# A decoder layer in split float32: fifteen places for high halves, and two projections and norms by pieces

### What is the reference?

```python
s = jnp.einsum('bshd,bmhd->bhsm', q, k) * (MEM_HEAD_DIM ** -0.5)      # 4 heads, 256 memory rows
p = jax.nn.softmax(s, axis=-1)
o = jnp.einsum('bhsm,bmhd->bshd', p, v).reshape(B, S, D_MODEL)
x = layer_norm(DN_ALPHA * x + o @ w_mem_o, ln2_g, ln2_b)
f = x @ w_ffn_in                                                      # 1024 -> 2 x 2816
ff = (jax.nn.silu(f[..., :FFN_HIDDEN]) * f[..., FFN_HIDDEN:]) @ w_ffn_out
x = layer_norm(DN_ALPHA * x + ff, ln3_g, ln3_b)
```

### Which lines change?

The ring of high halves gets 15 places: the 6 of `w_hi`, 2 where `gated` and the split queries lay, 3 where the gates lay, and 4 of the 12 places on the memory keys. The last two sets were raw places before, so the second half of the stream has 24 raw places, 7 fewer than before. The high halves are split up to 9 chunks ahead in the feed-forward (4 before), and the high and low splits of `mem_o` and of the first `ffn_in` chunks are moved ahead of the memory attention's small steps. `mem_o` and the down projection go into three PSUM banks (512, 256 and 256 columns), and their last three chunks are finished piece by piece. The second and third norm, and the turn of x2, go by quarters of 256 columns. The first four chunks of the feed-forward begin with all their high-by-high matmuls, before the low parts of the turned quarters are there. A shortened diff:

```diff
-RING, LEAD = 6, 4
+RING, LEAD, LEAD_FFN = 6, 4, 9
...
-                                  range(RAW + RAW_WINDOW, FIRST_MEM)),
-    ("mem_v", 4): (AT["mem_v", 4] + FIRST_MEM, ON_MEM_KEYS),
-    ("mem_v", KT - 1): (AT["mem_v", KT - 1] + FIRST_MEM + len(ON_MEM_KEYS),
+                                  range(RAW + RAW_WINDOW, RAW + RAW_WINDOW + RAW_HEADS)),
+    ("mem_v", KT - 1): (AT["mem_v", KT - 1] + RAW + RAW_WINDOW + RAW_HEADS,
...
-def lead(name, k, ahead=LEAD):
+HI_SPARE, HI_GATES = 2, RAW_GATES
+HI_FREED = {AT["ret_o", 6]: range(RING, RING + HI_SPARE),
+            AT["mem_q", 0]: range(RING + HI_SPARE, RING + HI_SPARE + HI_GATES),
+            AT["mem_o", 5]: range(RING + HI_SPARE + HI_GATES, RING + HI_SPARE + HI_GATES + len(ON_MEM_KEYS))}
+HI_SLOT, HI_BEFORE = {}, {}
+order, last_user = [*range(RING)], {}
+for i in RING_ITEMS:
+    order = [*HI_FREED.get(i, ()), *order]
+    slot = order.pop(0)
+    order.append(slot)
+    HI_SLOT[i], HI_BEFORE[i] = slot, last_user.get(slot)
+    last_user[slot] = i
+def lead(name, k, ahead=None):
+    if ahead is None:
+        ahead = LEAD_FFN if name.startswith("ffn") else LEAD
...
-WARM_START, WARM_NORM, WARM_TURN = 9, 14, 4
+WARM_START, WARM_NORM, WARM_TURN = 9, 8, 1
...
+def quarter(n):
+    return slice(n * HALF // 2, (n + 1) * HALF // 2)
+PIECES = (half(0), quarter(2), quarter(3))
+MEM_O_BANKS, DOWN_BANKS = (2, 3, 7), (6, 7, 5)
...
-            return w_hi[:, RING_AT[i] % RING, 0:width(i)], raw_lo(i)
+            s = HI_SLOT[i]
+            for group in (w_hi, hi_spare, hi_gates):
+                if s < group.shape[1]:
+                    return group[:, s, 0:width(i)], raw_lo(i)
+                s -= group.shape[1]
+            return hi_mem[:, ON_MEM_KEYS[s] - FIRST_MEM, :], raw_lo(i)
...
+            if name == "x2":
+                return tuple(t[:, 2 * n:2 * n + 2, :] for t in (tb_hi, tb_lo))
...
-                 "hidden": 4 + n % 2, "mem_out": 6 + n % 2}.get(name, 6 + n)
-            return ps[:, b, 0:P * (group_tiles(n) if name == "hidden" else 2 if name == "mem_out" else 4)]
+                 "hidden": 4, "mem_out": 6, "x2": 4 + n}.get(name, 6 + n)
+            return ps[:, b, 0:P * (group_tiles(n) if name == "hidden" else 2 if name in ("mem_out", "x2") else 4)]
...
+            def onto_pieces(banks, l_hi, l_lo, hi, lo, start):
+                for b, cols in zip(banks, PIECES):
+                    x = triple(ps[:, b, 0:cols.stop - cols.start], l_hi, l_lo, hi[:, cols], lo[:, cols], start, False)
+                return x
+            def project_pieces(name, ks, banks, l_hi, l_lo):
+                for k in ks:
+                    hi, lo = chunk_hi(name, k), chunk_lo(name, k)
+                    onto_pieces(banks, l_hi[:, k, :], l_lo[:, k, :], hi, lo, k == 0).then_inc(ring_used, 1)
+            def finish_pieces(banks, terms):
+                for n, (b, cols) in enumerate(zip(banks, PIECES)):
+                    for l_hi, l_lo, name, k in terms:
+                        hi, lo = chunk_hi(name, k), chunk_lo(name, k)
+                        x = triple(ps[:, b, 0:cols.stop - cols.start], l_hi, l_lo, hi[:, cols], lo[:, cols], False,
+                                   k == terms[-1][3])
+                        if n == 2:
+                            x.then_inc(ring_used, 1)
+                    if n < 2:
+                        x.then_inc((first_half, third_quarter)[n], 1)
...
-                if h >= 2:
-                    wait_turn("mem_out", h - 2)
+                if h:
+                    wait_turn("mem_out", h - 1)
...
-                project("mem_o", range(2 * h, 2 * h + 2), 2, ta_hi, ta_lo)
+                project_pieces("mem_o", range(2 * h, min(2 * h + 2, KT - 3)), MEM_O_BANKS, ta_hi, ta_lo)
...
-            project("mem_o", range(2, 3), 2, ta_hi, ta_lo)
+            project_pieces("mem_o", range(2, 3), MEM_O_BANKS, ta_hi, ta_lo)
             turn_attended(2)
-            project("mem_o", range(3, 4), 2, ta_hi, ta_lo)
+            project_pieces("mem_o", range(3, 4), MEM_O_BANKS, ta_hi, ta_lo)
...
-            project("mem_o", range(6, KT), 2, ta_hi, ta_lo, first_bank_first=2)
+            finish_pieces(MEM_O_BANKS, [(ta_hi[:, k, :], ta_lo[:, k, :], "mem_o", k) for k in range(KT - 3, KT)])
             keep_warm(WARM_NORM, 0, ta_hi[:, 0, :], ta_hi[:, 0:4, :])
-            for n in range(2):
+            def turn_x2(n):
                 pe.wait_ge(ln_done, 3 + n)
-                turn("x2", n, x2[:, half(n)])
-                if n == 0:
-                    keep_warm(WARM_TURN, 0, ta_hi[:, 0, :], ta_hi[:, 0:4, :])
+                turn("x2", n, x2[:, quarter(n)], 2)
+            turn_x2(0)
+            keep_warm(WARM_TURN, 0, ta_hi[:, 0, :], ta_hi[:, 0:4, :])
+            turn_x2(1)
...
-                    for h in range(2):
-                        x = triple(ps[:, 6 + h, :], hT_hi[:, j % 2, k, :], hT_lo[:, j % 2, k, :], hi[:, half(h)],
-                                   lo[:, half(h)], j == 0 and k == 0, False)
-                    x.then_inc(ring_used, 1)
-            up(0, range(group_chunks(0)))
+                    onto_pieces(DOWN_BANKS, hT_hi[:, j % 2, k, :], hT_lo[:, j % 2, k, :], hi, lo, j == 0 and k == 0
+                                ).then_inc(ring_used, 1)
+            first = range(4)
+            for c in first:
+                hi = chunk_hi("ffn_in0", c)
+                pe.wait_ge(turn_hi, TURN_AT["x2", c // 2])
+                for h in range(2):
+                    mm(ps[:, h, :], tb_hi[:, c, :], hi[:, half(h)], start=c == 0)
+            for c in first:
+                hi, lo = parts(AT["ffn_in0", c])
+                wait_turn("x2", c // 2)
+                for h in range(2):
+                    x = mm(ps[:, h, :], tb_lo[:, c, :], hi[:, half(h)])
+                chunk_lo("ffn_in0", c)
+                for h in range(2):
+                    x = mm(ps[:, h, :], tb_hi[:, c, :], lo[:, half(h)])
+                x.then_inc(ring_used, 1)
+                if c < 2:
+                    turn_x2(c + 2)
+            up(0, range(4, group_chunks(0)))
...
-            down(FFN_GROUPS - 2, range(2, group_tiles(FFN_GROUPS - 2)))
-            j, n = FFN_GROUPS - 1, group_tiles(FFN_GROUPS - 1)
+            j, n = FFN_GROUPS - 1, group_tiles(FFN_GROUPS - 2)
+            down(j - 1, range(2, n - 1))
             wait_turn("hidden", j)
-            for h in range(2):
-                for k in range(n):
-                    hi, lo = chunk_hi(f"ffn_out{j}", k), chunk_lo(f"ffn_out{j}", k)
-                    x = triple(ps[:, 6 + h, :], hT_hi[:, j % 2, k, :], hT_lo[:, j % 2, k, :], hi[:, half(h)],
-                               lo[:, half(h)], False, k == n - 1)
-                    if h:
-                        x.then_inc(ring_used, 1)
-                    elif k == n - 1:
-                        x.then_inc(first_half, 1)
+            finish_pieces(DOWN_BANKS, [(hT_hi[:, g % 2, k, :], hT_lo[:, g % 2, k, :], f"ffn_out{g}", k)
+                                       for g, k in ((j - 1, n - 1), (j, 0), (j, 1))])
...
-                    if i in RING_AT and RING_AT[i] >= RING:
-                        act.wait_ge(ring_used, RING_AT[i] - RING + 1)
+                    if HI_BEFORE.get(i) is not None:
+                        act.wait_ge(ring_used, RING_AT[HI_BEFORE[i]] + 1)
+                    if HI_SLOT.get(i) in range(RING + HI_SPARE, RING + HI_SPARE + HI_GATES) and HI_BEFORE[i] is None:
+                        act.wait_ge(mix_ready, 2)
...
-            hi_to(lead("mem_q", KT - 1))
+            hi_to(lead("mem_q", KT - 1, 6))
...
-            hi_to(lead("mem_v", 1))
+            hi_to(lead("mem_v", 1, 7))
...
-            hi_to(lead("mem_v", KT - HALVED - 1, HALVED + 1))
+            hi_to(AT["mem_o", 5])
...
-            hi_to(AT["mem_o", 2])
+            hi_to(AT["mem_o", 6])
...
+                hi_to((AT["mem_o", 7], AT["ffn_in0", 1])[m])
...
-            hi_to(AT["mem_o", 6])
+            hi_to(AT["ffn_in0", 4])
...
-            hi_to(lead("mem_o", KT - 1))
+            hi_to(AT["ffn_in0", 7])
             norm_root(1)
-            turn_high("x2", 0)
-            turn_high("x2", 1)
+            for n in range(2):
+                turn_high("x2", n)
+            turn_high("x2", 2)
+            turn_high("x2", 3)
...
-                hi_to(lead(f"ffn_in{j}", last))
+                hi_to(lead(f"ffn_in{j}", last, 5 if j == 0 else LEAD_FFN))
...
-                hi_to(lead(f"ffn_in{j}", group_chunks(j) // 2 - 1))
+                hi_to(lead(f"ffn_in{j}", group_chunks(j) // 2 - 1, 5 if j == 1 else LEAD_FFN))
...
+            def norm_by_quarters(ln, banks, last, residual, to):
+                for n, (b, cols) in enumerate(zip(banks, PIECES)):
+                    if n == 2:
+                        after_chunk(dve, *last)
+                    else:
+                        dve.wait_ge((first_half, third_quarter)[n], (ln + 2, ln)[n])
```

(76 more changed lines are left out.)

### Where does the old version spend its time?

One profiled execution on the slowest core, in us unless ns is written; L12 is line 12 of the kernel. 1 busy time (PEld: TensorE's weight loads), 2 busy tenths in 40 slices (PEclk: granted clock), 3 DMA queues, 4 the chain that ended last, 5 costly groups with the idle time before them and its releaser, 6 DMA issues.

```text
span 496.7 us, 6207 instructions; the slowest of 8 cores (495.1 to 496.7 us)
## 1 busy us (share of the span) xinstructions
PE 483.4 (97%) x2357; PEld 396.5 (80%) x2357; DVE 362.4 (73%) x427; ACT 279.6 (56%) x358; POOL 25.1 (5%) x14
## 2 busy tenths in 40 slices
PE   6999999999999999999999999999999899999994
PEld 5888888888888888888888898897887688888883
DVE  3759774378555544837869789899558899889896
ACT  4554122368453354735667765658547677679671
POOL 0000000000000000210111900000000000000000
PEclk8999999999999999999999999999999999999998
DMA  8999301288566298820110999999979999999901
GB/s 208 320 329 301 129 0 44 85 228 275 193 196 201 97 269 278 248 92 2 42 44 0 270 330 313 321 334 309 330 250 268 332 338 335 313 334 334 325 5 42
DMA packets 30413, 107.57 MB, mean 217 GB/s; under 512 B 3504, under 2 KB 3888, under 8 KB 30384
## 3 DMA queue, kind: packets, MB, share of 16 engines
q1 hardware_dynamic: 30384, 107.18, 67.5%
HBM read 106.64 MB, written 0.52 MB: 216 GB/s over the span
## 4 chain that ended last, share of the span: by engine, by line
PE 90%; DVE 6%; DMA 1%; issue 1%; ACT 1%; SPq 0%; ACTq 0%; DVEq 0%
PE ps L473 87%; PE ps L516 3%; DVE lo_first L1135 2%; DMA raw_first<-windowT 1%; DVE stats L1382 1%; DVE lo_gates L1135 0%; ACT w_hi L918 0%; DVE mq L1395 0%; DVE x L1395 0%; DVE x L1390 0%; DVE mq L1390 0%; DVE mq L1379 0%; DVE x L1379 0%; DVE mix_sb L1361 0%; DVE mix L1353 0%
## 5 line engine op out<-in xcount | busy, mean ns | idle before, releaser
L1135 DVE TENSOR_TENSOR lo_first<-raw_first,w_hi 128x1024 fp32r<-128x1024 f32 (+1 forms) x103 | 122.5, 1231 | 25.8 <-ACT w_hi L918 25.7
L918 ACT ACTIVATE w_hi<-raw_first 128x1024 fp32r<-128x1024 f32 (+1 forms) x109 | 108.8, 1046 | 21.3 <-PE ps L473 14.9
L473 PE MATMUL ps<-w_hi,x_hi 128*128 128x512 f32 x208 | 70.4, 396 | 2.3 <-ACT x_hi L918 2.3
L473 PE MATMUL ps<-w_hi,x_lo 128*128 128x512 f32 x208 | 71.2, 401 | 0.0
L473 PE MATMUL ps<-lo_first,x_hi 128*128 128x512 f32 x174 | 59.6, 402 | 0.0
L473 PEld LDWEIGHTS ps<-w_hi,x_hi 128*128 128x128 f32 x208 | 39.2, 189 | 12.2 <-ACT x_hi L918 3.0
L473 PEld LDWEIGHTS ps<-w_hi,x_lo 128*128 128x128 f32 x208 | 39.7, 191 | 9.6
L473 PE MATMUL ps<-w_hi,tb_hi 128*128 128x512 f32 x120 | 45.6, 402 | 1.1 <-DVE lo_first L1135 1.1
L473 PE MATMUL ps<-w_hi,tb_lo 128*128 128x512 f32 x120 | 44.9, 395 | 0.0
L473 PEld LDWEIGHTS ps<-lo_first,x_hi 128*128 128x128 f32 x174 | 33.2, 191 | 7.7
L1135 DVE TENSOR_TENSOR lo_mem<-raw_mem,w_hi 128x1024 fp32r<-128x1024 f32 x24 | 27.9, 1218 | 1.0 <-ACT w_hi L918 1.0
(11 more groups left out here) (244 smaller groups left out, 1010.9 us busy)
## 6 DMA issues: line engine op xcount, KB each, us to landing
raw_first<-stream SPq DMA_DIRECT2D x101, 512.0 KB, 8.7
raw_mem<-stream SPq DMA_DIRECT2D x24, 512.0 KB, 18.2
raw_gates<-stream SPq DMA_DIRECT2D x19, 512.0 KB, 14.9
raw_heads<-stream SPq DMA_DIRECT2D x16, 512.0 KB, 19.0
raw_window<-stream SPq DMA_DIRECT2D x15, 512.0 KB, 17.2
raw_first<-tokens SPq DMA_DIRECT2D x8, 512.0 KB, 6.7
raw_first<-windowT SPq DMA_DIRECT2D x5, 512.0 KB, 14.0
ln_gain<-rows SPq DMA_DIRECT2D x3, 512.0 KB, 18.4
```

The costliest lines, as they stand in the source:

```text
L473: return pe.matmul(out, l, r, start=start, stop=stop, skip_group_check=True)
L918: act.activation(parts(i)[0], raw_as_parts(i), ACT.Copy).then_inc(hi_done, 1)
L1135: dve.tensor_tensor(lo, raw_as_parts(i), f32(hi), ALU.subtract).then_inc(lo_done, 1)
```

### What were the times without the change?

| | before |
|---|---|
| median of 3 runs (lowest to highest) | 499.22 us (498.32 to 499.80) |
| profiled execution, its own time | 498.48 us |
| span of its slowest core (all cores) | 496.7 us (495.1 to 496.7) |
| TensorE busy | 483.4 us (97%) |
| VectorE busy | 362.4 us (73%) |
| ScalarE busy | 279.6 us (56%) |
| HBM read | 106.64 MB, mean 216 GB/s over the span |

### Did it help?

The edit cost 0.82% of the run time.

The changed kernel takes 503.19 us, median of 6 runs (502.24 to 504.75), beside 498.85 us for the kernel before (6 runs, 498.16 to 499.80): a ratio of 1.0082, 95% interval 1.0068 to 1.0096. It is slower by 4.3 us. The profiled execution's slowest core, core 3, has a span of 500.7 us, and the eight cores lie far apart, from 491.3 to 500.7 us (before: 495.1 to 496.7 us).

A forecast was written before the change was run, and what follows sets the result against it. The prediction took TensorE to bound the kernel where the change acts, with the weight stream close behind. Its terms summed as 499.2 - 1.1 - 3.2 - 0.1 + 1.6 = 496.4 us, range 494.4 to 498.5.

The forecast's parts named there:

- The memory projection: At the end of the memory projection, VectorE splits late low halves of weights earlier, in idle time: about 1.1 us off.
- The second norm: Between memory projection and feed-forward, working by pieces starts the first feed-forward matmul 3.4 us after the projection: 3.2 us off.
- The third norm: In the third norm, statistics time is gained but more, shorter steps are paid for: 0.1 us off.
- The late stream: In the feed-forward, seven fewer raw places end the stream near 477 us and ScalarE waits for last chunks: 1.6 us back.
- strongest way to the other side: Stream ends 10 us or more later, the nine-chunk lead stalls each group's turn: near 501.5 us; slower had chance 0.11.

### Why was the prediction wrong?

The forecast was 496.4 us, faster by 2.8 us; measured were 503.19 us, slower by 4.3 us. The first two steps held and the third missed by 0.4 us; one term, what the late weight stream gives back, was mis-sized by a factor of five, and it decided the sign.

**The memory projection, 1.1 us.** The forecast was that splitting the weights earlier takes 1.1 us off the path. From the turn of the softmax to the last matmul of the projection the kernel before took 27.0 us on its slowest core and the changed one 25.9 us on its own: right. On core 0, though, these early splits wait for their chunks and delay the softmax, 2.2 us in all (none on the other seven cores). That was not forecast.

**The second norm, 3.2 us.** The forecast was that the second norm by pieces puts the first feed-forward matmul 3.4 us after the projection. Measured were 3.5 us, for 6.6 us before: right.

**The third norm, 0.1 us.** The forecast was a gain of 0.1 us from the norm by quarters. Measured was a loss of about 0.3 us. A VectorE step over 256 columns takes 0.48 us and one over 512 takes 0.75 us, so two of the former are slower than one of the latter, and in the last norm nothing waits for the first quarter. The Trainium skill, VectorE: DVE Perf Modes, section The TRN2 errata — SBUF-src ops pay a fixed extra latency per instruction, says that a fixed cost per instruction weighs most on small operands; the trace agrees, as 0.48 us is far above half of 0.75 us.

**The late stream, forecast to give back 1.6 us.** This is the step that failed. The mechanism was named: seven fewer raw places delay the weight stream, and ScalarE, which splits nine chunks ahead, waits for the last chunks before it takes the turned hidden tiles. Its size, 1.6 us given without a working, was wrong in four ways. First, the stream moved 187 GB/s instead of 286 GB/s between 355 and 382 us, 5.1 chunks less on the slowest core rather than the four forecast, and its last chunk landed at 479.0 us on that core, where the forecast was the end of the whole stream near 477 us. (The forecast also read the stream of the kernel before as waiting for places from 361 us on; its row shows it full up to about 367 us.) Second, the forecast lay too near the middle: cores landed their last chunk between about 471.7 and 479.0 us, and the slowest core is what counts. There TensorE stood idle 5.2 us for the turned tiles, and 1.7 us on the fastest. Third, a landing isn't yet the end of the wait: on that core TensorE ran out of work at 476.93 us, and from the landing at 479.0 us to its restart at 482.09 us there are 3.1 us of splits, first of the last chunk on both engines and then of the tiles. By these rows I estimate that a landing at 477 us, as forecast, would have cost about 3 us already. Fourth, the forecast priced a wait and nothing behind it: after the 5.2 us the granted clock was 0.50 for 4.6 us, about 2.2 us more. Together with a smaller wait of 0.5 us for the turned tiles of the group before, and 0.4 us for two quarters of the second norm's result that are now turned there, this is 8.3 us in the feed-forward, where 1.6 us were forecast.

**The main cause of the slowdown** is the program order that the lead of nine chunks sets on ScalarE and VectorE, together with a stream that the lost raw places made late. With the lead alone set back from 9 to 4 chunks, and the lost places, the pieces and the quarters all kept, the kernel took 496.89 us, 6.3 us below the change and at a ratio of 0.9954 (0.9934 to 0.9974) to the kernel before, and no core of its profile waited for turned hidden tiles any more. The lost places alone don't do it: the kernel before with only the seven places taken away, which has a lead of 4, took 499.24 us, a ratio of 1.0002, although its stream, too, ran until after 478 us on its slowest core. With four of the places given back and the lead of 9 kept, the change took 498.70 us, a ratio of 0.9998: most of the loss is gone, but the lead still costs 2.2 us against that of 4. What it costs with all seven places back was not run. The place in the program was shown too: with only the order in the last group changed, so that the turned tiles and the gating come ahead of the last splits, the time was 498.35 us, a ratio of 0.9988, with 1.6 us of idle time left that the new order itself makes.

The forecast's strongest way to the other side, a stream 10 us late at which the nine-chunk lead stalls the turn of each group, near 501.5 us, came close to what happened; slower was given a chance of 0.11. The last transfers of the stream ended about 8 us later (479.0 us for about 471 us on the slowest cores), and the stall was not in each group: it stands in the last one, with 0.5 us at the tiles of the group before on core 3 and 1.4 us on core 7.

**What stays open.** No run isolates the price of the low clock: with 22 matmuls without use put into the idle time the kernel took 503.47 us, as TensorE on the slowest core then idled elsewhere first. The traces bound it, though. With a lead of 4 the feed-forward takes 95.5 us from its first to its last matmul on every core, without a wait. In the changed kernel it is that plus the idle time, within 0.1 us, on the two cores whose clock stayed at 1.00, and 1.6 to 2.7 us more than that on the six whose clock fell (2.3 us on core 3, near the 2.2 us read from its matmuls). Why the clock fell behind some gaps and not behind others is open.

### What carries over to other kernels?

A longer lead of a prefetched split isn't free when the same engine also does short, urgent work in program order: each step of the lead puts one more possible wait for data in front of that work, so set the lead by what has landed at that point on the slowest core, or place the urgent work first. Places taken from the raw stream to lengthen the ring move its landing times later at the same time, so the two sides of such a trade have to be priced together, here at the last groups, where all the stalls stood. Before forecasting a gain on a kernel whose bottleneck engine never idles, price what an idle gap costs behind itself, too.

### What did the runs show of the hardware that was not expected?

The granted clock did not follow the length of an idle gap alone. In the changed kernel it stayed at 1.00 behind 1.7 us of idle time on core 1, and had a mean of 0.69 over the 5.5 us behind 4.0 us on core 6 and of 0.50 over the 5.4 us behind 3.7 us on core 0; but in the run with the added matmuls it had a mean of 0.66 over the 4.9 us behind only 2.2 us on core 3, and with four raw places given back it stayed at 1.00 behind 2.7 us on core 6.

Cores with the same program saw the stream end at different times. In the changed kernel ScalarE began the last split at 478.6 and 471.8 us on cores 0 and 1, at 473.6 and 479.0 us on cores 2 and 3, at 478.5 and 474.5 us on cores 4 and 5, and at 475.5 and 478.5 us on cores 6 and 7: in each pair of neighbours one is 3 to 7 us ahead. In the run with the added matmuls it was another member in some pairs (472.4 and 478.5 us on cores 0 and 1). The member that saw the stream end later had also been the later one at the turn of the softmax, by 1.7 to 4.5 us in the changed kernel (361.5 and 357.0 us on cores 0 and 1), so a part of the spread is older than the feed-forward. In the kernel before, the two were 0.9 to 1.7 us apart there, and TensorE waited for no late chunk. What sets the members of a pair apart was not tested.
